# The forget gate's bias of an attention layer: added as extra matmul rows in place of a broadcast mask

## Chip, cores and metric

One core of a Trainium2 chip. The metric is device time in microseconds (us) of one execution; lower is better.

## The reference

A stack of four attention layers on x (1 x 256 x 1024, fp32), then a second block with a pooling and attention mixer and a large feed-forward part of 128 x 128 experts. The four layers are MLA, window attention, forget attention ("fox") and MLA again. Each ends with `x = layernorm(alpha * x + y)`. What the change touches is the third:

```python
h = x @ w_in                      # q, k, v: 16 heads of 64; 16 forget logits; gate
log_f = log_sigmoid(f_logit + b_f)
cum = cumsum(log_f, axis=1)       # 16 heads, 256 positions
s = einsum(q_blk, k) * 64 ** -0.5
s = s + c_q[..., :, None] - cum_t[:, :, None, :]     # + cum[query] - cum[key]
s = where(k_pos <= q_pos, s, -1e30)
p = softmax(s)
o = p @ v
return (o * silu(gate)) @ w_out
```

The query's own term is constant along a row of the softmax, so the kernel before leaves it out and adds only minus the key's cumulative sum.

## The kernel before

All engines run programs written out by hand, joined by semaphores. Weights come as one stream of chunks of 128 x 2048 fp32; SyncE loads them in half-chunks ("pieces", 512 KB) into four raw slots. Every piece is split into a high and a low part: ScalarE writes `w_hi` (L978), VectorE `w_lo` (L1231), into a ring of four; a raw slot is free for the next load when VectorE has split it. TensorE multiplies the three products of parts (L597 to L599). It may run up to four pieces behind the splits; a piece is split into a ring slot only when TensorE has used the one before in it.

The fox layer: q, the 16 forget logits, k, v and the first half of the gate are projected in this order. VectorE computes the log sigmoid and its cumulative sum along the free axis (`forget`, 16 rows, L1524 to L1527). GpSimd then stores minus the sum to HBM (L523), loads it back to all 128 partitions, three times 16 x 128 columns (L478, `arena<-x_spill`), and adds the causal mask to two of the three parts (L531). The result, `forget_mask`, is 128 x 16 x 3 x 128.

TensorE issues the scores of heads 0 and 1 (L684), then the second half of the gate, then the head loop (L730): in iteration i the scores of head i+1, the three transposes of the probabilities of head i-1 (L715) and the three output products of head i-2 (L725 to L727). The scores of one head are one 64-row matmul of 128x128 and one of 128x256; odd heads lie in the upper half of the 128 rows. Between them stand, in iterations 0, 5, 7, 9, 11 and 13, chunks of a product for a later block that reads the raw stream directly (`ada_chunk`, L661, "modulation chunk"). In an iteration i VectorE adds the mask to the scores of head i (`scale_mask`, L1342), takes the negated row maxima (L1346, L1347), and normalises and gates the outputs of head i-2 (`normalise`, L1359, L1366), with a sum of the modulation product (L1320) in iterations 8, 12 and 16. ScalarE does the exponentials (L1044) and copies the transposed probabilities (L1052). Before the loop VectorE splits the pieces up to the end of the gate's first half and four ahead, and then waits for the masks (`f_masked`, L1371). ScalarE evicts the gate with Silu (L1024).

The diff also uses two things that the kernel before already holds but never reads: the constant `headrow` (16 columns, one per head, with ones in rows h, 32+h, 64+h and 96+h) and the input `aug_in` (`forget_rows`: 128 x 2 x 256, ones in rows 0 to 15 and 64 to 79 of the first half, and in rows 32 to 47 and 96 to 111 of the second).

Of the kernel before, what the change touches and what calls it, by code (L numbers as in the profile page):

```python
# [22 lines left out]
P = 128  # L23
S = 256
# [144 lines left out]
def build(nc, x_in, stream, table_in, bands_in, ln_in, mla_norm_in, sinks_in, wf_in, bf_in, c_in, bada_in, g2_in,  # L169
          pool_w_in, pool_scale_in, aug_in, keys_in, x_spill, mod_rows, out):  # L170
    n_chunks = stream.shape[0]
    with ExitStack() as ctx:
# [3 lines left out]
        def sem(name):  # L176
            return ctx.enter_context(nc.semaphore(name))
# [46 lines left out]
        def bank_of(unit, part):  # L224
# [13 lines left out]
                    o=cut(8192, B, D))  # L238

        forget_mask = cut(11264, HEADS, 3, P)  # L240
# [139 lines left out]
        fox_loaded, moba_loaded, g2_loaded = sem("fox_loaded"), sem("moba_loaded"), sem("g2_loaded")  # L380
# [13 lines left out]
        f_abs, f_exp, f_ready = sem("f_abs"), sem("f_exp"), sem("f_ready")  # L394
        f_stored, f_spread, f_masked = sem("f_stored"), sem("f_spread"), sem("f_masked")
# [80 lines left out]
        def _(pool):  # L476
            def load(dst, src, signal):
                pool.dma_start(dst, src).then_inc(signal, 16)  # L478

            def rows(src):  # L480
                return src.partition_broadcast(P)
# [29 lines left out]
            for l in range(DEPTH):  # L511
# [8 lines left out]
                if layers[l]["kind"] == "fox":  # L520
                    sums = x_spill[0:2].rearrange("a b n -> (a b n)")
                    pool.wait_ge(f_ready, 1)
                    pool.dma_start(sums.rearrange("(h t) -> h t", t=S), forget[:, 0]).then_inc(f_stored, 16)  # L523
                    pool.wait_ge(f_stored, 16)
                    spread = sums.rearrange("(h t) -> h t", t=S).partition_broadcast(P)
                    for part, block in ((0, 0), (1, 0), (2, 1)):
                        load(forget_mask[:, :, part], spread[:, :, block * P:(block + 1) * P], f_spread)
                    pool.wait_ge(f_spread, 48)
                    own = const("causal")[:, 0:P].unsqueeze(1).broadcast_to([P, HEADS, P])
                    for part in (0, 2):  # L530
                        pool.tensor_tensor(forget_mask[:, :, part], forget_mask[:, :, part], own, ALU.add).then_inc(f_masked, 1)  # L531
# [46 lines left out]
        def _(pe):  # L578
# [97 lines left out]
            def scores(h, q, k):  # L676
# [11 lines left out]
            def first_scores(q, k):  # L688
                for h in range(2):
                    scores(h, q, k)  # L690
# [15 lines left out]
            def attention(heads, q, k, v, ada=0, late=(), beside=()):  # L706
# [23 lines left out]
                for i in range(heads + 2):  # L730
                    if ada and i == 0:
                        wait_put(pe, late[:1])
                        ada_chunk(0)
                    if beside and i == 2:
                        wait_put(pe, late)
                    if i != 1 and max(i + 1, 2) < heads:
                        scores(max(i + 1, 2), q, k)
# [14 lines left out]
            for L in layers:  # L752
# [48 lines left out]
                else:  # L801
# [15 lines left out]
                    first_scores(queries, keys)  # L817
                    project(L["gate"][1])
                    attention(HEADS, queries, keys, lambda h, b: attn["v"][:, b, HD * h:HD * (h + 1)],
# [391 lines left out]
        def _(dve):  # L1211
# [111 lines left out]
            def attention(heads, kind, scale, o, gate, ada=None, between=None, gate_ready=None, last_split=None,  # L1323
# [46 lines left out]
                if kind == "fox":  # L1370
                    dve.wait_ge(f_masked, 2)  # L1371
# [87 lines left out]
            for L in layers:  # L1459
# [52 lines left out]
                else:  # L1512
# [14 lines left out]
                    dve.tensor_scalar(z, t, -1.0, None, ALU.mult).then_inc(f_ready, 1)  # L1527
# [314 lines left out]
```

## Time and profile before

| | |
|---|---|
| median of 3 runs | 1749.12 us (1742.01 to 1758.67) |
| profiled execution, own time | 1749.12 us |
| its span | 1747.3 us |
| mean granted TensorE clock | 0.949 of full |
| busy: TensorE, VectorE, ScalarE, GpSimd | 92%, 69%, 49%, 4% |

Times of rows are microseconds from the start of the span; a mean or form of an instruction is in ns where marked. An engine's busy share counts its own instructions, not its waiting. "PEld" is TensorE's weight load, which runs beside its matmuls. An fp32 matmul that is not split into parts shows as two records, so the scores of one head are four. "Granted clock" is the share of full speed that TensorE was given: 1.00 is 2.4 GHz, 0.50 is 1.2 GHz. A row's bracket tells how long its engine had been idle and what ended that.

### The profile page before, as it was taken

How to read it: one execution, taken by the hardware profiler on the slowest of the kernel's cores; microseconds unless marked ns; L12 is line 12 of the kernel's file. 1: busy time of each engine (PE TensorE's matmuls, PEld its weight loads, DVE VectorE, ACT ScalarE, POOL GpSimd, SP SyncE). 2: the span in 40 equal slices, each digit the busy share in tenths (PEclk: the TensorE clock that was granted, in tenths of full speed). 3: DMA queues.
4: the chain of work that ended last, by engine and by line, in shares of the span. 5: the costliest groups of instructions: out<-in, count | busy, mean ns of one | idle time of the engine just before them, and what ended most of it. 6: DMA issues, size and time to landing. Idle time of an engine off the chain costs nothing.

```text
span 1747.3 us, 31092 instructions
## 1 busy us (share of the span) xinstructions
PE 1609.0 (92%) x10670; PEld 1382.6 (79%) x10670; DVE 1199.7 (69%) x2566; ACT 863.0 (49%) x1380; POOL 71.3 (4%) x93
## 2 busy tenths in 40 slices
PE   7888998898988986998789999899999999999996
PEld 6766866796667765876689999899999777778885
DVE  4775555655566656555656999788877999975554
ACT  4654354344435643445435666665555444445553
POOL 1110100102010200000000000000000000000000
PEclk9998998999789988998989999999999999999998
DMA  7543453456435454542544555544444444566552
GB/s 267 188 146 114 158 168 117 157 185 204 157 123 190 153 175 168 182 156 92 177 139 136 169 184 176 180 144 157 164 158 145 156 166 159 166 204 193 193 192 83
DMA packets 77445, 285.89 MB, mean 164 GB/s; under 512 B 9376, under 2 KB 9408, under 8 KB 76096
## 3 DMA queue, kind: packets, MB, share of 16 engines
q1 hardware_dynamic: 73280, 266.95, 46.3%
q0 software_dynamic: 4096, 18.04, 3.0%
q8 instruction: 40, 0.66, 0.2%
q14 instruction: 29, 0.24, 0.0%
HBM read 282.82 MB, written 2.14 MB: 163 GB/s over the span
## 4 chain that ended last, share of the span: by engine, by line
PE 75%; DVE 16%; ACT 4%; issue 3%; DMA 2%; DVEq 0%; ACTq 0%; POOLq 0%
PE banks L597 21%; PE banks L599 20%; PE banks L598 20%; DVE w_lo L1231 4%; PE banks L920 3%; PE banks L684 2%; PE banks L639 2%; PE banks L715 2%; DMA raw<-stream 2%; PE banks L661 1%; PE banks L727 1%; PE banks L726 1%; ACT scratch L1044 1%; DVE arena L1635 1%; ACT w_hi L978 1%
## 5 line engine op out<-in xcount | busy, mean ns | idle before, releaser
L1231 DVE TENSOR_TENSOR w_lo<-raw,w_hi 128x1024 fp32r<-128x1024 f32 x456 | 566.4, 1246 | 356.1 <-ACT w_hi L978 353.2
L978 ACT ACTIVATE w_hi<-raw 128x1024 fp32r<-128x1024 f32 x456 | 482.5, 1059 | 555.9 <-PE banks L599 520.1
L597 PE MATMUL banks<-w_hi,xT_hi 128*128 128x512 f32 (+2 forms) x1140 | 455.8, 400 | 17.7 <-DVE xT_lo L1263 8.8
L598 PE MATMUL banks<-w_lo,xT_hi 128*128 128x512 f32 (+2 forms) x1140 | 445.9, 391 | 0.0
L599 PE MATMUL banks<-w_hi,xT_lo 128*128 128x512 f32 (+2 forms) x1140 | 445.7, 391 | 0.0
L597 PE MATMUL banks<-xT_hi,w_hi 128*128 128x256 f32 x1360 | 393.4, 289 | 2.1 <-DVE arena L1283 1.2
L599 PE MATMUL banks<-xT_hi,w_lo 128*128 128x256 f32 x1360 | 387.3, 285 | 0.0
L598 PE MATMUL banks<-xT_lo,w_hi 128*128 128x256 f32 x1360 | 387.3, 285 | 0.0
L597 PEld LDWEIGHTS banks<-w_hi,xT_hi 128*128 128x128 f32 x1140 | 219.2, 192 | 64.2 <-issue 14.0
L597 PEld LDWEIGHTS banks<-xT_hi,w_hi 128*128 128x128 f32 x1360 | 263.7, 194 | 3.6 <-issue 3.6
L598 PEld LDWEIGHTS banks<-xT_lo,w_hi 128*128 128x128 f32 x1360 | 263.6, 194 | 0.0
L599 PEld LDWEIGHTS banks<-xT_hi,w_lo 128*128 128x128 f32 x1360 | 263.0, 193 | 0.0
L599 PEld LDWEIGHTS banks<-w_hi,xT_lo 128*128 128x128 f32 x1140 | 218.5, 192 | 45.7
L598 PEld LDWEIGHTS banks<-w_lo,xT_hi 128*128 128x128 f32 x1140 | 219.5, 193 | 41.2
L639 PE MATMUL banks<-kept,arena 128*128 128x128 f32 (+1 forms) x354 | 63.1, 345 | 73.2 <-DVEq L1453 25.0
L639 PEld LDWEIGHTS banks<-kept,arena 128*128 128x128 f32 (+1 forms) x354 | 53.4, 174 | 82.8 <-DVEq L1453 27.0
L1044 ACT ACTIVATE scratch<-scratch,neg_max 128x128 f32<-128x128 f32 (+1 forms) x144 | 64.0, 445 | 52.6 <-DVE neg_max L1347 52.4
L1690 DVE TENSOR_TENSOR scratch<-scratch 128x256 bf16<-128x256 bf16 x384 | 88.1, 284 | 0.0
L1024 ACT ACTIVATE arena<-banks 128x512 f32<-128x512 f32 (+3 forms) x80 | 45.0, 584 | 69.3 <-PE banks L599 45.5
L978 ACT ACT_TABLE_LOAD x32 | 41.1, 1283 | 61.4 <-PE banks L599 61.4
L684 PE MATMUL banks<-arena 64*128 64x128 f32 (+3 forms) x288 | 66.8, 364 | 2.0 <-issue 2.0
L920 PEld LDWEIGHTS banks<-scratch 128*128 128x128 bf16 x1536 | 53.0, 98 | 19.5 <-issue 16.7
(186 smaller groups left out, 1433.2 us busy)
## 6 DMA issues: line engine op xcount, KB each, us to landing
raw<-stream SPq DMA_DIRECT2D x504, 512.0 KB, 3.6
arena<-ln_in POOLq DMA_DIRECT2D x4, 1024.0 KB, 4.9
arena<-x_spill POOLq DMA_DIRECT2D x4, 1024.0 KB, 11.7
arena<-mod_rows POOLq DMA_DIRECT2D x2, 1536.0 KB, 7.6
arena<-g_in POOLq DMA_DIRECT2D x3, 512.0 KB, 7.9
arena<-x_in SPq DMA_DIRECT2D x1, 1024.0 KB, 5.1
arena<-bands_in POOLq DMA_DIRECT2D x1, 1024.0 KB, 5.1
arena<-keys_in POOLq DMA_DIRECT2D x1, 1024.0 KB, 5.0
```

The source lines that it names most:

```text
L597: pe.matmul(out, stationary[0], moving[0], start=first, stop=False, **k)
L598: pe.matmul(out, stationary[0], moving[1], start=False, stop=False, **k)
L599: return pe.matmul(out, stationary[1], moving[0], start=False, stop=last, **k)
L639: mm = pe.transpose(bank_of(unit, t // 2)[0:unit.width, (t % 2) * S + b * P:(t % 2) * S + (b + 1) * P], src[:, b, c:c + unit.width], ident)
L684: mm = pe.matmul(bank[:, cols[0]:cols[1]], qh[:, qb * P:(qb + 1) * P], kh[:, 0:n], start=(qb == 0), stop=True, skip_group_check=True)
L715: mm = pe.transpose(banks[:, 6, c * P:(c + 1) * P], probs[:, g % 2, c * P:(c + 1) * P], ident)
L920: mm = pe.matmul(banks[:, 4 + s % 2, t * HALF:(t + 1) * HALF], hot2[:, s % 2, t // 2, :, t % 2], hot1[:, s % 2, part, t // 2, :, t % 2], s ...
L978: act.activation(w_hi[:, s], half_raw(s), ACT.Copy).then_inc(piece_hi, 1)
L1024: act.activation(dst, src, fn).then_inc(evac_act, 1)
L1044: ins = act.activation(probs[:, g % 2, lo:hi], s_sb[:, g % 2, lo:hi], ACT.Exp, bias=neg_max[:, g % 4, b:b + 1], accum_out=row_sum[:, g % 4 ...
L1231: dve.tensor_tensor(w_lo[:, s], half_raw(s), w_hi[:, s].bitcast(F32), ALU.subtract).then_inc(piece_lo, 1)
L1690: ins = dve.tensor_tensor(hot1[:, s % 2, part], match1, picks[2 + part].broadcast_to(mine), ALU.mult)
```

## The change

The mask is no longer built. Instead the forget bias comes out of TensorE. VectorE writes 8 times the sum and minus 8 times the sum (the scores are later multiplied by 1/8) into rows beside the ones of `aug`, once for each half of the 128 rows; for each head it multiplies the query side by the head's column of `headrow` (`head_rows`, 48 x 256), which keeps only that head's rows, and TensorE adds two matmuls over 48 rows to the scores of each head. So both terms, of the query and of the key, are now added. `scale_mask` takes the plain causal mask. The constant rows are loaded once, in layer 0.

```diff
+        attn = dict(..., aug=cut(13056, 2, S))
+        aug = cut(13568, 2, S)
-        forget_mask = cut(11264, HEADS, 3, P)
# GpSimd
-                if layers[l]["kind"] == "fox":
-                    pool.wait_ge(f_ready, 1)
-                    pool.dma_start(sums.rearrange("(h t) -> h t", t=S), forget[:, 0]).then_inc(f_stored, 16)
-                    pool.wait_ge(f_stored, 16)
-                    for part, block in ((0, 0), (1, 0), (2, 1)):
-                        load(forget_mask[:, :, part], spread[:, :, block * P:(block + 1) * P], f_spread)
-                    pool.wait_ge(f_spread, 48)
-                    for part in (0, 2):
-                        pool.tensor_tensor(forget_mask[:, :, part], forget_mask[:, :, part], own, ALU.add).then_inc(f_masked, 1)
+                if l == 0:
+                    load(aug.rearrange("p a n -> p (a n)"), aug_in, aug_loaded)
# TensorE, scores(h)
+                if fox:
+                    pe.wait_ge(aug_ready, h + 1)
                 for cols, qb, n in (((0, P), 0, P), ((P, 3 * P), 1, 2 * P)):
                     mm = pe.matmul(bank[:, cols[0]:cols[1]], qh[:, qb * P:(qb + 1) * P], kh[:, 0:n],
-                                   start=(qb == 0), stop=True, skip_group_check=True)
+                                   start=(qb == 0), stop=not fox, skip_group_check=True)
+                    if fox:
+                        r = HD * (h % 2)
+                        mm = pe.matmul(bank[:, cols[0]:cols[1]], attn["aug"][r:r + 48, h % 2, qb * P:(qb + 1) * P],
+                                       aug[r:r + 48, 1, 0:n], start=False, stop=True, skip_group_check=True)
# VectorE, attention
+                def head_rows(h):
+                    if h >= 2:
+                        dve.wait_ge(scores_full, g0 + h - 1)
+                    r = HD * (h % 2)
+                    dve.tensor_scalar(attn["aug"][r:r + 48, h % 2], aug[r:r + 48, 0], const("headrow")[r:r + 48, h:h + 1], None,
+                                      ALU.mult).then_inc(aug_ready, 1)
                 def scale_mask(h):
                     g = g0 + h
+                    if kind == "fox" and h + 1 < heads:
+                        head_rows(h + 1)
                     dve.wait_ge(scores_full, g + 1)
...
-                        added = forget_mask[:, h].rearrange("p c n -> p (c n)") if kind == "fox" else const("causal")
-                        ins = dve.scalar_tensor_tensor(out=s_sb[:, g % 2], in0=raw_scores, scalar=scale, in1=added,
+                        ins = dve.scalar_tensor_tensor(out=s_sb[:, g % 2], in0=raw_scores, scalar=scale, in1=const("causal"),
...
                 if kind == "fox":
-                    dve.wait_ge(f_masked, 2)
+                    head_rows(0)
# VectorE, after the scan
-                    dve.tensor_scalar(z, t, -1.0, None, ALU.mult).then_inc(f_ready, 1)
+                    dve.wait_ge(aug_loaded, 16)
+                    for r in (0, HD):
+                        note(dve.tensor_scalar(aug[r + 32:r + 32 + HEADS, 0], t, 8.0, None, ALU.mult))
+                        note(dve.tensor_scalar(aug[r:r + HEADS, 1], t, -8.0, None, ALU.mult))
+                    settle()
```

## Rows read from the trace of the kernel before

**Rows 1.** The page: the chain's shares of the span by engine.
```profile
PE 75%; DVE 16%; ACT 4%; issue 3%; DMA 2%; DVEq 0%; ACTq 0%; POOLq 0%
```

**Rows 2.** Chain that ended last, 405 to 490 us: start, us, what.
```profile
425.35 5.33 DMA raw<-stream
...
432.64 1.58 PE banks L684 x4
```

**Rows 3.** Timeline of GpSimd: start, us, engine line op, [idle before, released by].
```profile
408.48 10.13 POOL L531 TENSOR_TENSOR arena<-arena 128x2048 f32<-128x2048 f32 x2 [19.17 <-DMA arena<-x_spill]
```

**Rows 4.** Timeline of VectorE, 374 to 428 us.
```profile
383.04 0.28 DVE L1527 TENSOR_SCALAR arena<-arena 16x256 f32<-16x256 f32 x1
385.73 1.23 DVE L1231 TENSOR_TENSOR w_lo<-raw,w_hi 128x1024 fp32r<-128x1024 f32 x1 [1.27 <-ACT w_hi L978]
409.89 10.94 DVE L1231 TENSOR_TENSOR w_lo<-raw,w_hi 128x1024 fp32r<-128x1024 f32 x3 [2.63 <-ACT w_hi L978]
420.75 0.55 DVE L1342 SCALAR_TENSOR_TENSOR scratch<-banks,arena 128x384 f32<-128x384 f32 x1
```

**Rows 5.** Timeline of TensorE and ScalarE around the first scores.
```profile
411.73 0.93 PE L684 MATMUL banks<-arena 64*128 64x128 f32 x8
413.39 1.06 ACT L978 ACTIVATE w_hi<-raw 128x1024 fp32r<-128x1024 f32 x1
419.75 0.51 PE L597 MATMUL banks<-w_hi,xT_hi 128*128 128x512 f32 x1 [1.42 <-DVE w_lo L1231]
423.02 1.06 ACT L978 ACTIVATE w_hi<-raw 128x1024 fp32r<-128x1024 f32 x1 [3.59 <-DMA raw<-stream]
425.56 1.08 ACT L1024 ACTIVATE arena<-banks 128x512 f32<-128x512 f32 x2 [1.49 <-PE banks L599]
```

**Rows 6.** The same timeline, the first modulation chunk before the head loop.
```profile
430.72 1.92 PE L661 MATMUL banks<-raw,c_col 128*32 128x512 f32 x4 [1.41 <-DMA raw<-stream]
```

**Rows 7.** The same, the loop at the lower clock level.
```profile
434.26 0.56 DVE L1342 SCALAR_TENSOR_TENSOR scratch<-banks,arena 128x384 f32<-128x384 f32 x1 [7.80 <-PE banks L684]
434.98 1.65 PE L684 MATMUL banks<-arena 64*128 64x128 f32 x4
438.56 1.65 PE L684 MATMUL banks<-arena 64*128 64x128 f32 x4
...
447.30 1.93 PE L661 MATMUL banks<-raw,c_col 128*32 128x512 f32 x8
```

**Rows 8.** The same, the loop at full clock.
```profile
456.05 0.92 PE L684 MATMUL banks<-arena 64*128 64x128 f32 x4
458.00 0.92 PE L684 MATMUL banks<-arena 64*128 64x128 f32 x4
458.57 0.68 DVE L1320 SCALAR_TENSOR_TENSOR arena<-banks,arena 128x512 f32<-128x512 f32 x1
458.84 1.06 PE L661 MATMUL banks<-raw,c_col 128*32 128x512 f32 x8
462.96 0.92 PE L684 MATMUL banks<-arena 64*128 64x128 f32 x4
463.13 0.47 DVE L1366 SCALAR_TENSOR_TENSOR arena<-banks,row_sum,arena 128x64 f32<-128x64 f32 x2 [0.36 <-PE banks L727]
463.53 0.55 DVE L1342 SCALAR_TENSOR_TENSOR scratch<-banks,arena 128x384 f32<-128x384 f32 x1
```

**Rows 9.** Windows: stretch, us, busy of PE, PEld, DVE, ACT, POOL, clock, DMA.
```profile
418.60:430.70 12.10, 6.83 (x28) 4.60 (x28) 7.79 (x11) 6.12 (x13) 0.01 (x1) 1.00 0.64 206
430.70:451.20 20.50, 20.48 (x72) 13.10 (x72) 7.25 (x23) 7.02 (x22) 0.00 (x0) 0.50 0.31 96
451.20:471.70 20.50, 20.46 (x141) 13.48 (x140) 14.91 (x53) 10.87 (x40) 0.00 (x0) 1.00 0.61 206
```

**Rows 10.** Timeline of the window-attention layer: scores of heads 0 and 1.
```profile
228.66 1.57 PE L684 MATMUL banks<-arena 64*128 64x128 f32 x8
```

**Rows 11.** Windows of the window-attention layer, columns as in rows 9.
```profile
255.00:258.00 3.00, 3.00 (x19) 1.78 (x13) 0.79 (x5) 1.66 (x6) 0.00 (x0) 0.73 0.82 281
```

More of the change, by code:

```diff
@@ L237, in build @@
         attn = dict(qT=cut(0, KD, S), kT=cut(2048, KD, S), v=cut(4096, B, D), gate=cut(6144, B, D),
-                    o=cut(8192, B, D))
-        forget_mask = cut(11264, HEADS, 3, P)
+                    o=cut(8192, B, D), aug=cut(13056, 2, S))
+        aug = cut(13568, 2, S)
         forget = cut(10240, 3, S)[0:HEADS]
@@ L379, in build @@
         piece_hi, piece_lo, hidden_hi, hidden_lo = sem("piece_hi"), sem("piece_lo"), sem("hidden_hi"), sem("hidden_lo")
-        fox_loaded, moba_loaded, g2_loaded = sem("fox_loaded"), sem("moba_loaded"), sem("g2_loaded")
+        fox_loaded, moba_loaded, g2_loaded, aug_loaded = sem("fox_loaded"), sem("moba_loaded"), sem("g2_loaded"), sem("aug_loaded")
         piece_landed = [sem(f"piece_landed{s}") for s in range(RAW * CK // PK)]
@@ L393, in build @@
         out_full, out_taken = sem("out_full"), sem("out_taken")
-        f_abs, f_exp, f_ready = sem("f_abs"), sem("f_exp"), sem("f_ready")
-        f_stored, f_spread, f_masked = sem("f_stored"), sem("f_spread"), sem("f_masked")
+        f_abs, f_exp, aug_ready = sem("f_abs"), sem("f_exp"), sem("aug_ready")
         c_loaded, mod_stored, mod_loaded = sem("c_loaded"), sem("mod_stored"), sem("mod_loaded")
@@ L519, in _ @@
                     load(ada_sum[i][0:1], bada_in[:, n * COLS:(n + 1) * COLS], bada_loaded)
-                if layers[l]["kind"] == "fox":
-                    sums = x_spill[0:2].rearrange("a b n -> (a b n)")
-                    pool.wait_ge(f_ready, 1)
-                    pool.dma_start(sums.rearrange("(h t) -> h t", t=S), forget[:, 0]).then_inc(f_stored, 16)
-                    pool.wait_ge(f_stored, 16)
-                    spread = sums.rearrange("(h t) -> h t", t=S).partition_broadcast(P)
-                    for part, block in ((0, 0), (1, 0), (2, 1)):
-                        load(forget_mask[:, :, part], spread[:, :, block * P:(block + 1) * P], f_spread)
-                    pool.wait_ge(f_spread, 48)
-                    own = const("causal")[:, 0:P].unsqueeze(1).broadcast_to([P, HEADS, P])
-                    for part in (0, 2):
-                        pool.tensor_tensor(forget_mask[:, :, part], forget_mask[:, :, part], own, ALU.add).then_inc(f_masked, 1)
                 if layers[l]["kind"] == "mla":
@@ L674, in ada_rows, with scores @@
                         mm.then_inc(unit_full, 1)
-            def scores(h, q, k):
+            def scores(h, q, k, fox=False):
                 g = heads_done[0] + h
@@ L682, in scores, with first_scores @@
                 qh, kh = q(h), k(h)
+                if fox:
+                    pe.wait_ge(aug_ready, h + 1)
                 for cols, qb, n in (((0, P), 0, P), ((P, 3 * P), 1, 2 * P)):
                     mm = pe.matmul(bank[:, cols[0]:cols[1]], qh[:, qb * P:(qb + 1) * P], kh[:, 0:n],
-                                   start=(qb == 0), stop=True, skip_group_check=True)
+                                   start=(qb == 0), stop=not fox, skip_group_check=True)
[3 more added lines that the diff above has]
+                                       aug[r:r + 48, 1, 0:n], start=False, stop=True, skip_group_check=True)
                 mm.then_inc(scores_full, 1)
-            def first_scores(q, k):
+            def first_scores(q, k, fox=False):
                 for h in range(2):
-                    scores(h, q, k)
+                    scores(h, q, k, fox)
             half_taken = []
@@ L704, in project_half, with attention @@
                     drop_piece(mm)
-            def attention(heads, q, k, v, ada=0, late=(), beside=()):
+            def attention(heads, q, k, v, fox=False, ada=0, late=(), beside=()):
                 g0 = heads_done[0]
@@ L736, in attention @@
                     if i != 1 and max(i + 1, 2) < heads:
-                        scores(max(i + 1, 2), q, k)
+                        scores(max(i + 1, 2), q, k, fox)
                     if ada and i == 5:
@@ L816, in _ @@
                     keys = lambda h: attn["kT"][HD * (h % 2):HD * (h % 2 + 1), h // 2]
-                    first_scores(queries, keys)
+                    first_scores(queries, keys, True)
                     project(L["gate"][1])
-                    attention(HEADS, queries, keys, lambda h, b: attn["v"][:, b, HD * h:HD * (h + 1)],
+                    attention(HEADS, queries, keys, lambda h, b: attn["v"][:, b, HD * h:HD * (h + 1)], fox=True,
                               ada=ADA_CHUNKS, late=L["late"])
```

## The prediction

> **What bounds the kernel now.** I read the page first: TensorE holds 75% of the chain that ended last, VectorE 16% [rows 1]. The change touches one stage of one layer, so I read the rest there: the attention of the forget layer ("fox", third of four), from about 383 to 481 us. The chain of waits of that stage [rows 2] has two parts. Before the head loop it runs through the weight stream and VectorE: slow weight splits on VectorE [rows 4], a transfer of 5.33 us, then TensorE. From 430.7 us on it is TensorE alone: scores, transposes, scores, transposes, up to the end of the heads. The timeline shows why. Inside the loop one head takes 1.95 us from scores to scores at full clock [rows 8], 3.58 us at the lower level [rows 7], with no gap on TensorE: it is the bound. The table by windows gives the level: 0.50 (1.2 GHz) from 430.7 to 451.2 us, 1.00 (2.4 GHz) from there to 471.7, TensorE busy in 20.5 of 20.5 us in both [rows 9]. Ahead of the fall TensorE had been busy 6.83 of 12.10 us.
>
> **What goes.** GpSimd no longer writes the sums out, reads them back to all partitions and adds the causal mask: 19.17 us of waiting for the transfers, then 10.13 us in two 128x2048 adds [rows 3]. None of this is waited for directly: the masks are ready at 418.6 us, the first use starts at 420.75 [rows 4]. Its price is indirect. The adds lie over VectorE's weight splits: three of them take 10.94 us, where one takes 1.23 us in quiet times [rows 4]. TensorE waits 1.42 us for one of them [rows 5]. The late splits also make later transfers late (a transfer into the ring starts when VectorE has freed its slot): ScalarE waits 3.59 us for one, and the second half of the first modulation chunk (L661) comes at 430.72, TensorE idle 1.41 us before it [rows 5, 6]. The 3 MB read back no longer crowd the stream, but TensorE ran without a gap while they did, so I cost that at nothing.
>
> **What comes, in front of the stage.** The four small VectorE operations after the scan replace one of 0.28 us for 16x256 (L1527); VectorE then has 1.27 us of idle time before its next split [rows 4], which hides some 0.8 us, and four split pieces lie ahead of TensorE if it does not. Zero. The load of the constant rows is queued on GpSimd in layer 0, whose next work there waits for much later events. Zero.
>
> **The first scores.** Before, TensorE runs both first heads at 411.73 at once and goes on with the gate product [rows 5]. Now they wait for the head rows, which VectorE makes only after it has left its splits: the last of these waits for ScalarE, whose pass over that piece runs 413.39 to 414.45, behind two Silu evictions [rows 5]; then 1.23 on VectorE, 0.28 for the rows and 0.16 for the hand-over (L1342 ends 434.82, L684 starts 434.98 [rows 7]). With ScalarE some 0.3 to 0.5 us earlier, as its data land earlier, TensorE stands still for about 4.0 us. The first scores grow from 0.86 to about 1.5 us. The gate product ran from 412.6 (0.86 after 411.73) to 425.5 (its eviction starts at 425.56 [rows 5]), 12.9 us with the 1.42 of waiting and the restart; 10.9 to 11.4 without. So it ends near 428.1 instead of 425.5: 2.6 us late. But splits run at 1.23 again, so the two halves of the modulation chunk land by about 426 and 429.5, and the loop's first scores (432.6 before [rows 2]) start near 430.9 (first half of the chunk at 428.1, second when landed, 1.0 us). Net -1.7 us; bounds -2.5 (data at once) and +2.6 (nothing given back).
>
> **The extra products.** Each head gets two more matmuls over 48 rows, 128x128 and 128x256, with the same columns, in the row half of its head. The trace has no 48-row form. The nearest row: in the window-attention layer two heads in the same half (eight records) take 1.57 us, one head (four records) 0.92 [rows 10, 8], so 0.65 us for two more matmuls at full clock, 1.3 at half. The lower bound is near zero: heads 0 and 1 of this layer, in different halves, take 0.93 together [rows 5]; the upper is a whole head's 0.85. I take 0.65, as the halves are the same.
>
> **The new wait in the loop.** This carries the prediction. The scores of head i+1 need the rows of head i+1; VectorE makes these at the top of its iteration i, behind the normalisation of head i-3 (L1366), which waits for the outputs of head i-3 (L727). These are the last work of TensorE's previous iteration. So TensorE stops after every head until VectorE has answered; queued behind its wait are the scores, and all transposes and outputs after them. The price from one pair of heads [rows 8]: TensorE starts the next scores at 462.96, VectorE starts normalising at 463.13 (0.17 later) and its next instruction starts at 463.53 (0.40 on); the head rows stand there, 0.28, and 0.16 for the hand-over: 1.0 us, 1.1 at half clock. It falls on heads 4 to 15, twelve times. The modulation sum (L1320, 0.68 less the 0.07 by which such pairs overlap [rows 8]) lies in that path twice: 1.2 us. The lower bound is zero if VectorE's part were somehow hidden; the upper 1.3, with a row operation as long as a 128x384 one (0.55). The Trainium skill has a table (VectorE: DVE Perf Modes, "The TRN2 errata") by which a 256-element fp32 operation in a double mode takes 58 + 128 cycles, an estimate of 0.19 us against the 0.28 of the row, and the sum would be 1 us smaller; the trace's number is used.
>
> VectorE does not become the bound: 1.7 us of work per head, 2.0 with the rows, under a period of 3.6. The weight split between heads 3 and 4 (1.22 us) ends before the outputs that it precedes.
>
> **The sum.** Full clock: the old period 1.95 (scores 0.85, from 458.00 to 458.84; transposes and outputs 1.1 [rows 8]), products 0.65, wait 1.0: 3.6 us per head. Lower level: 3.58+1.3+1.1 = 6.0, of which scores 2.9, transposes 0.8 (432.6 to 434.98 less 1.58 [rows 2, 7]). The stretch from the third head's scores to the end of the last ones took 39.1 us before (432.6 to 471.7 [rows 2, 9]) and holds fourteen heads, two without the wait, and five modulation chunks (1.0 or 1.9 each [rows 7, 8]). How long TensorE is at the lower level decides. Before, it fell at 430.7 and rose at 451.2, behind the loop's first modulation chunk (447.3 [rows 7]). Taking the same fall and the same place of the rise: 2.9+0.8+4.9+6.0+6.0+7.9 = 28.5 us, then nine heads at 3.6 less the last one's 1.1, four chunks 4.0, the sums 1.2: 36.5. Together 65.0, or +25.9. With -1.7: 1749.1+24.2 = 1773.3 us. The profiled execution's own time is 1749.12 (span 1747.3), which is also the median of the runs shown.
>
> **Rivals.**
> - A, full clock throughout. For it: TensorE's idle time at 425 to 431 us, ahead of the fall [rows 6, 9], mostly goes. 1.5+0.4+2.6+12x3.6-1.1+5.0+1.2 = 52.8, +13.7-1.7: 1761 us.
> - C, lower level throughout. For it: TensorE is now idle a quarter of each head, and at the lower level before, fully busy, it still took 20.5 us to rise; in the window-attention layer it fell in mid-loop though its heads ran with small gaps only (a mean of 0.73 in one stretch [rows 11]). Against: there it rose again at once. 2.9+0.8+4.9+12x6.0-2.0+9.5+1.2 = 89.3, +50.2-1.7: 1798 us. The Trainium skill says that "the default state is throttled, and activity releases the throttle" (TensorE: Matmul & The Clock Gate, Part 1), by which a loop with more idle time would stay low: this is C, with its 1798 us.
> - D, the other side: not slower. One mechanism: the rows are ready before TensorE wants them. Then the loop is fourteen heads at 2.6 with no gap and, without the wait for data ahead of it, at full clock: 1.5+0.4+2.6+12x2.6-1.1+5.0 = 39.6, +0.5-1.7: 1748 us. It decides where VectorE's rows come less than 0.1 us after the outputs; the rows of 463 us put them at 1.0, so little speaks for it.
> - E, GpSimd's work did not cost anything and the head start is lost: +2.6 in place of -1.7 on any of the above, 1777 on mine.
>
> **Chances.** Mine (lower level for 15 to 45 us of the loop) with E 0.46, A 0.28, C 0.18, D 0.08. A measurement of this kernel can tell about 1% (17.5 us) from no change. Slower by over 1% means above 1766.6: mine and C, 0.64 less a little for the lower edge, 0.62; within 1%: A, most of D and that edge, 0.34; faster 0.04. My case's own range is 1766 to 1784; the range from A with a small margin to C is 1757 to 1800.
>
> **What would show it.** The chain of the loop alternates TensorE L684, VectorE L1366, and the new row operation. TensorE idles about 1.0 us before the scores of each head from the fifth on, released by the head rows; 4 us before the first scores; L1231 never over 1.3 us between 409 and 420; scores of a head near 1.5 us at full clock. Wrong if TensorE has no gap before L684 in the loop, or if the 48-row products cost under 0.3 us per head. The size is wrong if the level is not 0.50 for about 28 us from 431 on.

## The result and the profile after

| | before | after |
|---|---|---|
| median of the compared runs | 1751.4 us (1742.0 to 1758.7) | 1797.3 us (1794.5 to 1799.9) |
| profiled execution, span | 1749.1, 1747.3 us | 1797.6, 1795.8 us |
| third head's scores start | 432.6 us | 433.9 us |
| from there to the end of the last scores | 39.1 us | 81.8 us |
| transposes of the attention's output start | 481.0 us | 526.0 us |

The ratio is 1.0265, 95% interval [1.0211, 1.0319]: slower. The forecast was 1773 us (1757 to 1800). The direction and the range hold, but the measured change, 46 us against the median of the same comparison, is about twice the forecast one (24 us).

Of the 48.5 us by which the span grew, the head loop holds 42.7, its start 1.3, the way from the last scores to the transposes of the attention's output (L639 before, L627 after; "the turn" below) 0.9; the remaining 3.6 lie behind it, in stages that the change does not touch. Of the 1.3, 0.5 arise even before VectorE's scan of the forget logits, which starts at 382.33 us before and at 382.79 after. The page has one entry that was hardly there before, the idle time ahead of the main scores: 2.0 us before, 19.5 after (L674 in the kernel after; columns: busy us, mean ns, idle before it and who ended it):

```profile
PE 76%; DVE 15%; ACT 4%; issue 3%; DMA 1%; DVEq 0%; ACTq 0%; POOLq 0%
...
L674 PE MATMUL banks<-arena 64*128 64x128 f32 (+3 forms) x288 | 73.8, 379 | 19.5 <-DVE arena L1328 17.5
```

The new row operation L1328 is the releaser. Its own line in the trace, and the thirteen waits on it:

```profile
L1328 DVE TENSOR_SCALAR arena<-arena x16: 334/346/355, 415.5 to 512.4; 48x256 f32<-48x256 f32 x16
...
  PE banks L674: 17.5, 13
```

One wait stands ahead of the first scores. The timeline of the kernel after there (start, duration, idle before it in brackets) shows what [rows 4, 5] show of before:

```profile
414.36 1.23 DVE L1225 TENSOR_TENSOR w_lo<-raw,w_hi 128x1024 fp32r<-128x1024 f32 x1 [2.46 <-ACT w_hi L972]
415.50 0.73 DVE L1328 TENSOR_SCALAR arena<-arena 48x256 f32<-48x256 f32 x2
...
415.98 0.46 PE L674 MATMUL banks<-arena 64*128 64x128 f32 x2 [3.73 <-DVE arena L1328]
```

The other twelve are in the loop. This is the chain of waits over one head, the part that in [rows 7, 8] was TensorE alone (start, duration, what):

```profile
446.89 0.76 PE banks L674 x2
447.65 0.43 PE banks L678 x2
448.07 0.85 PE banks L674 x2
448.93 0.85 PE banks L678 x2
449.78 0.83 PE banks L709 x3
...
451.36 0.44 PE banks L721 x2
...
451.89 0.13 DVE arena L1370
...
452.09 0.28 DVE arena L1370
452.37 0.26 DVE arena L1328
452.63 0.14 issue
452.77 0.76 PE banks L674 x2
```

The period is 452.77 - 446.89 = 5.88 us. Scores with their 48-row products (L674, L678) take 2.9, transposes and outputs (L709 to L721) 2.0; then TensorE stands while VectorE normalises the head before (L1370), makes the rows (L1328), and hands over. The same steps at either level, and one behind the modulation sum (timeline of TensorE):

```profile
452.77 0.76 PE L674 MATMUL banks<-arena 64*128 64x128 f32 x2 [0.98 <-DVE arena L1328]
...
478.95 0.76 PE L674 MATMUL banks<-arena 64*128 64x128 f32 x2 [1.58 <-DVE arena L1328]
...
486.84 0.46 PE L674 MATMUL banks<-arena 64*128 64x128 f32 x2 [1.12 <-DVE arena L1328]
...
488.32 0.55 PE L709 MATMUL banks<-kept,scratch 128*128 128x128 f32 x3
```

The wait is 0.98 to 1.13 us, 1.58 with the sum; the scores take 1.48 us at 2.4 GHz (486.84 to 488.32). All of that is near the forecast. What is not is the clock (windows of the kernel after: the loop, a stretch of the gate product, then three stretches inside the loop; columns as in [rows 9]):

```profile
433.91:515.75 81.84, 67.66 (x265) 47.30 (x263) 27.27 (x91) 22.74 (x75) 0.00 (x0) 0.57 0.26 87
417.50:424.30 6.80, 6.80 (x18) 4.88 (x16) 2.50 (x7) 0.28 (x1) 0.00 (x0) 0.50 0.11 42
437.94:458.42 20.48, 17.39 (x64) 12.74 (x65) 6.96 (x22) 5.59 (x19) 0.00 (x0) 0.50 0.24 78
458.42:461.84 3.42, 2.31 (x16) 1.81 (x16) 2.07 (x7) 1.00 (x4) 0.00 (x0) 1.00 0.87 309
461.84:485.73 23.89, 20.20 (x76) 13.70 (x75) 6.42 (x22) 5.37 (x18) 0.00 (x0) 0.50 0.18 55
```

A mean of 0.57 over the loop is 71 us at 0.50 and 11 at 1.00. Before, it was at 0.50 for 18.6 us of the loop. The course differs too. Before, the level fell ahead of the loop, rose after 20.5 us and held to the loop's end. After, it falls 4 us into the loop and rises at 458.4 us, behind the first modulation chunk, as forecast, but the rise lasts only 3.4 us, with TensorE busy 2.31 of 3.42 us; a second rise at 485.7 us lasts as long. The gate product, at 1.00 before, also runs 6.8 us at 0.50, from 1.5 us after the end of the 3.73 us in which TensorE stood.

### The profile page after: what moved, and what is told of

Read it like the earlier page. It is cut to its first block, busy times and chain, and to the rows that moved or that the text cites. A ratio compares the mean times of both kernels' runs of the same rounds, so it can differ in the third digit from the quotient of the medians.

```text
span 1795.8 us, 31252 instructions
## 1 busy us (share of the span) xinstructions
PE 1645.5 (92%) x10734; PEld 1410.9 (79%) x10734; DVE 1199.2 (67%) x2585; ACT 864.6 (48%) x1380; POOL 57.7 (3%) x88
## 4 chain that ended last, share of the span: by engine, by line
PE 76%; DVE 15%; ACT 4%; issue 3%; DMA 1%; DVEq 0%; ACTq 0%; POOLq 0%
PE banks L585 21%; PE banks L586 20%; PE banks L587 20%; DVE w_lo L1225 4%; PE banks L914 3%; PE banks L674 2%; PE banks L627 2%; PE banks L709 2%; PE banks L649 1%; PE banks L721 1%; PE banks L720 1%; ACT scratch L1038 1%; PE banks L678 1%; PE banks L719 1%; DVE arena L1370 1%
## 5 line engine op out<-in xcount | busy, mean ns | idle before, releaser
L1225 DVE TENSOR_TENSOR w_lo<-raw,w_hi 128x1024 fp32r<-128x1024 f32 x456 | 559.3, 1230 | 366.1 <-ACT w_hi L972 363.2
L585 PEld LDWEIGHTS banks<-w_hi,xT_hi 128*128 128x128 f32 x1140 | 220.1, 193 | 62.9 <-issue 14.4
L627 PE MATMUL banks<-kept,arena 128*128 128x128 f32 (+1 forms) x354 | 64.2, 349 | 73.3 <-DVEq L1457 25.0
L627 PEld LDWEIGHTS banks<-kept,arena 128*128 128x128 f32 (+1 forms) x354 | 54.1, 176 | 83.1 <-DVEq L1457 27.0
L1370 DVE SCALAR_TENSOR_TENSOR arena<-banks,row_sum,arena 128x64 f32<-128x64 f32 x128 | 30.4, 279 | 91.9 <-PE banks L721 91.3
L674 PE MATMUL banks<-arena 64*128 64x128 f32 (+3 forms) x288 | 73.8, 379 | 19.5 <-DVE arena L1328 17.5
```

What stands on the lines that cost most here:

```text
L585: pe.matmul(out, stationary[0], moving[0], start=first, stop=False, **k)
L627: mm = pe.transpose(bank_of(unit, t // 2)[0:unit.width, (t % 2) * S + b * P:(t % 2) * S + (b + 1) * P], src[:, b, c:c + unit.width], ident)
L1225: dve.tensor_tensor(w_lo[:, s], half_raw(s), w_hi[:, s].bitcast(F32), ALU.subtract).then_inc(piece_lo, 1)
L1370: ins = dve.scalar_tensor_tensor(out=o[:, b, h * HD:(h + 1) * HD], in0=src, scalar=r[:, b:b + 1], in1=gate[:, b, h * HD:(h + 1) * HD], op0 ...
```

## The experiments

The reading to be tested: the waits themselves are worth about 13 us, and the rest is that TensorE stays at its lower level while it is interrupted once a head. The rivals: the 48-row products are dearer than they look; the wait ahead of the first scores starts a low stretch that the loop then only inherits; GpSimd's removed work was worth something after all. Beside the runs e1 to e12 the kernel before has a median of 1757 to 1759 us; beside the kernel after it had 1751.4, so a difference between 1797.3 and a run below is uncertain by these 6 us. They go with the clock: in the 69 runs of the kernel before that stand beside e1 to e12 the time runs from 1743.8 us at a mean granted clock of 0.955 to 1766.8 at 0.936, most near 1757 at 0.945, while its profiled execution had 1749.1 us at 0.949. "Loop" is the time from the start of the third head's first score matmul to the start of the last head's last one, "level low" the time at 0.50 between the third head's scores and the turn, "period" that of a head without a modulation chunk, all of the profiled execution; two values of a period are those at the higher and at the lower level.

| run | us, median | ratio to before, 95% | loop, us | period, us | level low, us |
|---|---|---|---|---|---|
| before | 1757 | | 38.8 us | 1.95 / 3.58 | 24.6 us |
| after | 1797.3 | 1.0265 [1.0211, 1.0319] | 80.4 | 5.88 | 81.2 |
| e1 all rows early | 1748.0 | 0.9967 [0.9937, 0.9996] | 39.4 | 2.60 | 3.7 |
| e2 waits, no products | 1779.0 | 1.0133 [1.0082, 1.0184] | 63.0 | 2.97 / 4.60 | 56.6 |
| e3 neither | 1739.9 | 0.9906 [0.9879, 0.9934] | 32.3 | 1.95 | 6.6 |
| e4 four fillers | 1766.6 | 1.0053 [1.0028, 1.0079] | 53.6 | 3.63 | 0.6 |
| e5 rows two heads ahead | 1754.0 | 0.9998 [0.9967, 1.0029] | 39.3 | 2.60 | 5.0 |
| e6 first rows early | 1792.9 | 1.0211 [1.0190, 1.0232] | 81.5 | 5.89 | 80.7 |
| e7 one filler | 1787.5 | 1.0184 [1.0122, 1.0247] | 65.6 | 3.62, then 5.89 | 35.8 |
| e8 before, no additions | 1740.9 | 0.9908 [0.9878, 0.9939] | 32.1 | 1.94 | 6.9 |
| e9 mask by matmul | 1777.0 | 1.0104 [1.0069, 1.0140] | 62.9 | 4.13 | 70.0 |
| e10 two fillers | 1770.9 | 1.0084 [1.0046, 1.0121] | 54.9 | 3.63 | 7.7 |
| e11 additions on VectorE | 1742.0 | 0.9904 [0.9877, 0.9930] | 31.5 | 1.94 | 7.0 |
| e12 mask and two fillers | 1769.7 | 1.0066 [1.0047, 1.0086] | 56.7 | 5.09, then 2.83 | 35.2 |

### e1, e2, e3: waits and products apart

e1: the changed kernel with all sixteen head rows made right after the scan, in eight slots, between VectorE's splits of the v pieces.

```diff
-                    o=cut(8192, B, D), aug=cut(13056, 2, S))
+                    o=cut(8192, B, D), aug=cut(14336, 8, S))
...
+                    for u, n in zip(L["v"] + L["gate"][:1], (8, 8, 0)):
+                        for k in range(4):
+                            split_ahead(u.pieces_done - 4 + k)
+                            head_rows(n // 4)
+                        evacuate_only(u)
+                        split_ahead(u.pieces_done)
```

> The changed kernel with both new waits taken away: the rows of all sixteen heads are made between the splits of the v pieces, long before the first scores, in slots of their own. Theory (the wait is the cause, and it works mostly through TensorE's clock level): TensorE has no gap in the head loop, a head takes 2.6 us at full clock (1.95 + 0.65), the level is 1.00 for most of the loop; 1745 to 1762 us. Rival (the extra products are the cause, and pull the level down themselves): a head stays at 4.9 us at level 0.50, 14 heads and the chunks are 78 us where the kernel before took 39; about 1785 to 1790 us.

e2: the changed kernel without the 48-row products, the waits kept. e3: e1 without the products, so neither waits nor products. Both leave the forget bias out of the scores.

```diff
-                    if fox:
-                        r = HD * (h % 2)
-                        mm = pe.matmul(bank[:, cols[0]:cols[1]], attn["aug"][r:r + 48, h % 2, qb * P:(qb + 1) * P],
-                                       aug[r:r + 48, 1, 0:n], start=False, stop=True, skip_group_check=True)
```

> The changed kernel with the 48-row products left out (so the forget bias is missing from its scores) but all waits for head rows kept. Theory: the wait of 1.0 us per head alone is enough to hold the level at 0.50; a head takes 3.58 + 1.1 = 4.7 us, the loop 75 us against 39 before: about 1785 us. Rival (the products pull the level down, the wait costs only itself): level 1.00 for most of the loop, 12 waits of 1.0 us: 1758 to 1765 us.

> The changed kernel without products and without waits for them (the forget bias is missing): what is left of the change is that GpSimd's broadcast and adds are gone. Theory: VectorE's splits take 1.23 us each, TensorE does not wait in the gate product, the modulation chunk's data come earlier; if the level does not fall ahead of the loop, 8 us more are saved: 1738 to 1750 us. Rival (GpSimd's work cost nothing): as the kernel before, 1751 us. Against e1 it gives the price of the products: 14 x 0.65 = 9 us at full clock.

Measured: e1 1748.0 us, e2 1779.0, e3 1739.9. e1 and e3 lie in the ranges of their theories; e2 is 6 us below its theory's 1785, as its trace has both levels, and far above its rival. The windows of e1 and of after over the same stretch:

```profile
450.00:470.00 20.00, 19.25 (x133) 13.80 (x131) 12.21 (x43) 8.44 (x32) 0.00 (x0) 1.00 0.47 166
```
```profile
450.00:470.00 20.00, 16.92 (x71) 11.10 (x71) 5.83 (x21) 4.43 (x15) 0.00 (x0) 0.59 0.15 53
```

In 20 us e1 runs 133 matmul records, after 71. The products are in both, so they alone do not bring the lower level. Their price is e1 less e3: 8.0 us, and by the traces 2.60 - 1.95 = 0.65 us a head at the higher level and 5.88 - 4.60 = 1.28 at the lower (after and e2). The waits without the products (e2 less e3) cost 39 us, with them (after less e1) 49. And e3, which differs from the kernel before by GpSimd's work gone (and by the rows that VectorE still makes), is 17 us faster than it. The prediction had 4.3 us for that (the -1.7 of its start in place of rival E's +2.6), and e8 looks at it.

### e4, e7, e10: work added to the loop

The changed kernel, waits and all, with n more matmuls of 512 columns into an unused PSUM bank behind the outputs of each head: four, one and two.

```diff
                     if i >= 2:
                         outputs(i - 2)
+                        if fox and i < heads - 1:
+                            for _ in range(4):
+                                pe.matmul(banks[:, spare], xT_hi[:, 0, 0:P], xT_hi[:, 0:2], start=True, stop=True, skip_group_check=True)
```

> The changed kernel, with four more 512-column matmuls after the outputs of each head (their result goes to a PSUM bank that nobody reads), 0.9 us of work at full clock in the place where TensorE waits for head rows. It adds work and takes nothing away. Theory (the loss is mostly the clock level, and that falls because TensorE idles): the level stays at 1.00, a head takes 3.6 to 3.8 us instead of 5.9, about 1762 to 1770 us. Rival (the level is not the cause, or does not hang on the idle time): 1797 us or more.

> The changed kernel with one added 512-column matmul a head (0.21 us at the higher level) in place of the four that held the level. If any added work that shortens TensorE's idle time is enough: no lower level in the loop, periods of 3.6 us (the wait still sets them, the matmul lies in it), 1757 to 1767 us. If one is too little: the lower level for most of the loop, periods of 6.1 to 6.3 us, 1798 to 1802 us, slower than the changed kernel itself by the matmul's own 0.43 us at the lower level times twelve or less.

> The changed kernel with two added 512-column matmuls a head, between the one that gave 1787.5 us (the level fell again behind the modulation chunks) and the four that gave 1767 us. If the level depends on how little TensorE idles in each period: it falls later or for less than with one, 1762 to 1775 us. If four were needed: as with one, 1785 us or more.

Measured: with four 1766.6 us, two 1770.9, one 1787.5, none 1797.3. Work that nobody uses makes the kernel up to 31 us faster. The timeline and a window of e4:

```profile
447.79 1.18 PE L744 MATMUL banks<-xT_hi 128*128 128x512 f32 x4
449.10 0.46 PE L674 MATMUL banks<-arena 64*128 64x128 f32 x2
```
```profile
450.00:470.00 20.00, 19.20 (x116) 13.11 (x115) 9.56 (x35) 7.24 (x25) 0.00 (x0) 1.00 0.48 159
```

The fillers lie where TensorE waited anyway: they end 0.13 us before the scores that the rows release (447.79 + 1.18 = 448.97, 449.10), and the period is 3.63 us, the forecast full-clock period. So e4 is the case "all waits, higher level": against e5 (no waits in the loop, 2.60) a wait costs 1.03 us a head, twelve times 12.4 us. The remaining 31 us between e4 and after (26.8 in the loops of the two traces) are the level. e7 falls between its two expectations, and its runs spread (1775.8 to 1797.3); its trace shows both levels, with the fall at 467.7 us, in a modulation chunk:

```profile
447.00:467.00 20.00, 15.65 (x99) 10.60 (x99) 10.37 (x36) 6.39 (x24) 0.00 (x0) 1.00 0.40 138
470.00:490.00 20.00, 18.38 (x65) 12.76 (x64) 6.02 (x21) 4.43 (x15) 0.00 (x0) 0.50 0.27 94
```

TensorE counts as busy for less of the stretch at the higher level (15.65 of 20 us) than at the lower (18.38), since a matmul at 0.50 takes longer; the record counts (99 and 65) say what was done. e10 comes out in the first of its two cases, with 7.7 us at 0.50. e4 has nothing at 0.50 in the loop and only the last 0.6 us before the turn.

### e5, e6: the two places of the wait

e5: rows made two heads ahead, the wait before the first scores kept. e6: the rows of the first two heads made right after the scan, the waits in the loop kept.

```diff
 # e5
...
-                    dve.tensor_scalar(attn["aug"][r:r + 48, h % 2], aug[r:r + 48, 0], const("headrow")[r:r + 48, h:h + 1], None,
+                    dve.tensor_scalar(attn["aug"][r:r + 48, h // 2 % 2], aug[r:r + 48, 0], const("headrow")[r:r + 48, h:h + 1], None,
...
-                    if kind == "fox" and h + 1 < heads:
-                        head_rows(h + 1)
+                    if kind == "fox" and h + 2 < heads:
+                        head_rows(h + 2)
...
 # e6, after the scan
+                    for h in range(2):
+                        r = HD * h
+                        dve.tensor_scalar(attn["aug"][r:r + 48, h], aug[r:r + 48, 0], const("headrow")[r:r + 48, h:h + 1],
+                                          None, ALU.mult).then_inc(aug_ready, 1)
```

> The changed kernel with each head's scaled rows made two heads ahead (the rows have two slots for each half of the partitions), so that in the loop they are ready when TensorE comes to them; the first scores still wait for the first rows behind VectorE's splits, as in the changed kernel. If the twelve waits in the loop are what keeps TensorE at the lower level: no wait for the rows from the third head on, a period of 2.6 us at the higher level, the loop from the third head's scores to the last 38 to 42 us, 1750 to 1758 us. If the wait ahead of the first scores starts the lower level and the products alone keep it: periods of about 4.8 us through the loop, 67 us, 1780 us or more.

> The changed kernel with the rows of the first two heads made right after the scan, so that the first scores wait for nothing new; the waits inside the loop are kept. If the waits in the loop are the cause: first scores near 412 us, third head's near 428, periods near 5.9 us at the lower level for most of the loop, 1788 to 1796 us, only some 5 us off the changed kernel. If the first wait is what sets the level for all that follows: periods of 3.6 us at the higher level, loop 50 us, 1760 us.

Measured: e5 1754.0 us, e6 1792.9. The first scores in e5, then a window of e6:

```profile
419.83 0.76 PE L674 MATMUL banks<-arena 64*128 64x128 f32 x2 [3.73 <-DVE arena L1328]
```
```profile
450.00:470.00 20.00, 16.79 (x63) 11.92 (x59) 6.02 (x21) 4.43 (x15) 0.00 (x0) 0.50 0.31 105
```

e5 has the 3.73 us wait and a low stretch of 10.2 us in the gate product, yet its loop runs at the higher level with periods of 2.60; e6 has no such wait and its loop is at 0.50 from 437.0 us on without a break (71.7 us). The loop does not inherit its level: taking its own waits away is worth 43 us (after less e5). The first wait is worth 6.0 us (e5 less e1) or 4.4 (after less e6) in medians, and 8.4 or 7.1 from the scan to the turn in the traces.

### e8, e11: what GpSimd's work had cost

e8: the kernel before without GpSimd's two additions, its transfers kept. e11: a full kernel, in which VectorE makes the additions while it has nothing else to do.

```diff
 # GpSimd, e8 and e11
-                    for part in (0, 2):
-                        pool.tensor_tensor(forget_mask[:, :, part], forget_mask[:, :, part], own, ALU.add).then_inc(f_masked, 1)
 # VectorE, e11
+                    def masks_and_splits():
+                        split_ahead(L["gate"][1].pieces_done - 1)
+                        own_masks(2, HEADS)
...
+                    dve.wait_ge(f_spread, 48)
+                    own_masks(0, 2)
```

> The kernel before, without GpSimd's two additions of the causal part (its transfers are kept, VectorE waits for them; the forget heads' scores then lack the causal mask in their own block). If the additions slow VectorE's splits beside them: the split of 128 x 1024 near 1.23 us each again, first scores of the loop some 4 us earlier, 1748 to 1753 us. If the transfers are the disturbance: splits as slow as before, 1757 us, no change.

> The kernel before in full, but VectorE makes the two additions of the causal part: those of the first two heads before it scales their scores, those of the other fourteen (two operations of 128 x 1792) right behind the splits of the gate's second half, in the 7.8 us in which it idles ahead of the third head. If the cost of GpSimd's additions lay in what VectorE's splits lost beside them: splits of 1.23 us, head periods of 1.95 us from the fourth head on, 1739 to 1746 us, faster than the kernel before. If the additions themselves or their 4.5 us on VectorE are what costs: the third head's scores late by 4 us and the level low after them, 1755 us or more.

Measured: e8 1740.9 us, e11 1742.0, against 1757 and 1759 for the kernel before beside them. First the row of 10.94 us of [rows 4] and the additions of [rows 3] taken apart, in the kernel before (VectorE, VectorE, GpSimd, GpSimd):

```profile
409.89 4.25 DVE L1231 TENSOR_TENSOR w_lo<-raw,w_hi 128x1024 fp32r<-128x1024 f32 x1 [2.63 <-ACT w_hi L978]
414.07 5.63 DVE L1231 TENSOR_TENSOR w_lo<-raw,w_hi 128x1024 fp32r<-128x1024 f32 x1
408.48 4.58 POOL L531 TENSOR_TENSOR arena<-arena 128x2048 f32<-128x2048 f32 x1 [19.17 <-DMA arena<-x_spill]
413.03 5.59 POOL L531 TENSOR_TENSOR arena<-arena 128x2048 f32<-128x2048 f32 x1
```

Two splits were slow, and each ended 1.1 us after an addition did (414.14 after 413.06, 419.70 after 418.62): nearly a split's own 1.23 us, as if it had stood until the addition was over. The third took 1.21 us. Now VectorE in e8, in the same stretch, and in e11:

```profile
408.59 1.23 DVE L1228 TENSOR_TENSOR w_lo<-raw,w_hi 128x1024 fp32r<-128x1024 f32 x1 [2.11 <-ACT w_hi L975]
411.71 2.48 DVE L1228 TENSOR_TENSOR w_lo<-raw,w_hi 128x1024 fp32r<-128x1024 f32 x2 [1.89 <-ACT w_hi L975]
```
```profile
417.87 0.75 DVE L1530 TENSOR_TENSOR arena<-arena 128x256 f32<-128x256 f32 x2
...
425.90 3.95 DVE L1530 TENSOR_TENSOR arena<-arena 128x1792 f32<-128x1792 f32 x2
430.72 0.56 DVE L1339 SCALAR_TENSOR_TENSOR scratch<-banks,arena 128x384 f32<-128x384 f32 x1 [0.87 <-ACT scratch L1041]
```

With the transfers kept, a split takes 1.23 us; it was the additions that slowed the splits, and their removal is worth 16.5 us (10.7 to 21.4 by the interval), more than the 4 to 9 us that the expectation allowed. The two traces have to be compared from a common point, as e8 comes to this layer 2.3 us later. From the start of the scan (382.33 and 384.60 us) to the third head's scores e8 is 6.2 us shorter (44.1 against 50.2), and 6.7 in the loop (38.8 to 32.1), where the stretch at 0.50 right at the loop's start is gone. That makes 12.7 us to the turn; the rest of the 16.5 is not placed, and the profiled execution of before was 8 us under its median in these comparisons. On VectorE the same additions take 0.75 + 3.95 = 4.7 us, against 10.13 on GpSimd [rows 3]. They end at 429.85 us, just after the third head's scores start (429.7) and 0.87 us before VectorE takes these up, and cost nothing measurable: e11 less e8 is 1 us. e11 computes the full result and is the fastest full kernel tried: 1% faster than before (0.9904, [0.9877, 0.9930]), 3% than after.

### e9, e12: low with TensorE never idle

e9: the kernel before, the additions replaced by two products a head of a bf16 identity with a bf16 mask. e12: e9 with two fillers a head.

```diff
+                    if fox:
+                        mm = pe.matmul(bank[:, 2 * qb * P:(2 * qb + 1) * P], ident16, own16, start=False, stop=True,
+                                       skip_group_check=True)
```

> The kernel before in full, but the causal part of the forget heads' own blocks is no longer added by GpSimd: TensorE adds it in the bank, by two products a head of a bf16 identity with a bf16 mask (128 columns each, both cast by VectorE before the queries' evacuations). If the cost of GpSimd's work was its two additions beside VectorE's splits: splits of 1.23 us, first scores near 414 us, head periods 0.1 to 0.2 us over the 1.94 us without the additions, 1740 to 1747 us, faster than the kernel before and than the changed one. If the added bf16 products cost like the 48-row products (0.65 us a head), or a low level comes back: 1750 us or more.

> The kernel of the mask by matmul, whose TensorE was busy through the whole loop and yet at the lower level (periods of 4.13 us), with two added 512-column matmuls a head as in the kernel of two fillers. If idling behind a wait is what the lower level comes from: no wait is here to be filled, so the level stays low and the fillers only cost, periods of 5.0 us, 1785 to 1790 us. If dense matmuls in the period hold or bring back the higher level whatever the waits: periods of 3.6 to 3.7 us, loop 55 to 57 us, 1766 to 1772 us, faster than without them.

Measured: e9 1777.0 us, e12 1769.7. Timeline and window of e9:

```profile
451.82 0.79 PE L682 MATMUL banks<-arena 64*128 64x128 f32 x2
452.54 0.29 PE L685 MATMUL banks<-arena 128*128 128x128 bf16 x1
452.76 1.22 PE L682 MATMUL banks<-arena 64*128 64x256 f32 x2
453.91 0.29 PE L685 MATMUL banks<-arena 128*128 128x128 bf16 x1
```
```profile
450.00:470.00 20.00, 20.00 (x76) 12.46 (x75) 7.10 (x25) 5.90 (x20) 0.00 (x0) 0.50 0.31 106
```

It is the second of the two cases, 30 us above the first. The products cost more than thought: the period at 0.50 is 4.13 us against 3.58 before, 0.28 us a product. But the larger part is that e9 stays at 0.50 for 78.5 us from 435.4 on, and TensorE is busy in 20.00 of 20.00 us there. So a wait is not needed for the level to stay low. e12 shows it from the other side:

```profile
450.00:470.00 20.00, 20.00 (x73) 11.53 (x71) 4.88 (x18) 4.51 (x16) 0.00 (x0) 0.50 0.17 60
470.00:490.00 20.00, 20.00 (x123) 11.99 (x124) 10.95 (x38) 8.04 (x29) 0.00 (x0) 1.00 0.47 158
```

With the fillers the low stretch lasts 30.7 us and then ends, and the kernel is 7 us faster than without them although it does more: the total of the expectation's second case, but with a loop of two parts, periods of 5.09 us and then of 2.83, rather than 3.6 throughout. What these runs show is narrower than the reading they began with: in this loop a wait per head is enough to keep the level low for most of the time, and not necessary for it. Why e1 holds the level with the 48-row products and e9 loses it with two bf16 products is open. A short gap at the loop's start does not tell them apart: from 432 to 436 us, ahead of its fall, e9 was busy 3.50 of 4.00 us, and e3, busy 3.41 in the same window, stays at 1.00. Also open is why before rose after 20.5 us at 100% busy and e9 did not.

## Why the prediction was right, and where it was wrong

The kernels make a chain in which each differs from the next by about one step. In medians: before 1757.4; without the additions 1740.9 (-16.5); without the transfers too, but with early rows, 1739.9 (-1.0); products 1748.0 (+8.0); the first wait 1754.0 (+6.0); the waits in the loop 1797.3 (+43.3, of another comparison). That is 40 us in all, where the compared runs of before and after give 46. The profiled executions, each measured from the start of the scan to the turn (98.7, 86.0, 85.6, 93.1, 101.4, 143.2 us), give the same chain as -12.7, -0.4, +7.5, +8.4 and +41.8: 44.5 in all.

- **The failed step** is "How long TensorE is at the lower level decides", where I took the same fall and the same place of the rise as before: 28.5 us low, 65.0 us for the loop. The trace has 71 us low and 81.8 us. The fall came 4 us into the loop instead of ahead of it. The rise came where forecast, behind the loop's first modulation chunk, but was lost again after 3.4 us, and so was the next. The rise in before was that of a fully busy loop and could say nothing of one in which TensorE stands for a sixth of each head. Rival C, the lower level throughout, has the mechanism, and I gave it only 0.18, with the quick rise in the window-attention layer as the argument against it. That its 1798 us meet the measured 1797 so closely is partly luck: its loop of 89.3 us is 7.5 too long, as 11 us of the loop ran at 1.00, and this makes up for a start that is 3.0 too early and 4.5 us of growth behind the loop (0.9 and 3.6) that it had at nothing. The quoted rule of the Trainium skill (TensorE: Matmul & The Clock Gate, Part 1) that activity releases the throttle pointed the right way: after and e4 agree with it, 71 us low without added work, 0.6 with. e9 does not agree with it: TensorE is busy in 20.00 of 20.00 us there and stays at 0.50, and there the measurement decides.
- **The new wait in the loop** was right: 1.0 us forecast, 0.98 to 1.13 measured ten times, and 1.58 twice, behind the modulation sum: 13.8 us against 13.2 forecast; 1.03 us each by e4 against e5. Its chain is the forecast one. The period at the lower level was 5.88 us (6.0), at the higher 3.63 (3.6). Only the head rows were mis-sized: 0.334 to 0.355 us against 0.28 from a 16x256 row. The estimate of 0.19 us from the Trainium skill (VectorE: DVE Perf Modes, "The TRN2 errata") was further off; the measurement decides.
- **The extra products** were right: 0.65 us a head forecast and measured, fourteen heads 9.1 us, 8.0 in medians. Only the first two heads were mis-sized: with the products they take 2.1 us in e1 (412.04 to 414.10), against about 1.5 forecast and 0.86 before.
- **The first scores**: the stop was 3.73 us (about 4.0). The net at the loop's start was forecast at -1.7 us and is +1.3 (+0.9 from the scan on). What was left out is that TensorE, after this stop, fell to 0.50 for 6.8 us in the gate product. The two terms of the start are larger than thought and cancel: the third head's scores start at 426.9 us in e1, 5.7 earlier than before, and at 433.9 with the wait.
- **GpSimd's work** was costed through the start alone (4.3 us, within the -1.7). It was worth 16.5 us. I had seen the slow splits, but followed them only to the first modulation chunk; that the stretch at 0.50 which begins there would go with them stood in rival A alone. The transfers at nothing were right (e3 less e8: -1.0). Rival E, that GpSimd's work cost nothing, is refuted by e8.
- **Errors that met**: against the kernel before, the loop was under-costed by 16.8 us, the start by 3.0 and the stages behind by 4.5, 24 in all. But the loop's 16.8 hides two larger errors of opposite sign: the loop without any wait would have been at 1.00 throughout (e1), so the waits cost about 42 us there (81.8 less e1's 40.1) where the forecast gave them 25.4 (65.0 less rival D's 39.6); and the gain from GpSimd's work was put at 4.3 us, against 12.7 to 16.5. That the total stayed inside the range is partly luck.
- **Rival D**, rows ready in time, is what e1 and e5 build: 1748 us worked out, 1748.0 and 1754.0 measured; its loop of 39.6 us is right (40.1 and 40.0), the exact total in part luck, since the kernel before had a median of 1757 beside them.

## What to carry to other kernels

Before a wait is put into a tight TensorE loop, price it at both clock levels, and take the lower one for the whole loop as a main case, not a tail: here each wait of 1.0 us cost 3.6 us (43 us over twelve). Have operands made an iteration earlier, with one more slot, so that the answer of the slower engine is never on the way from head to head. And look at what a helper engine's long operation does to its neighbours: 10 us of GpSimd additions that nobody waited for cost 13 to 16 us, and the same additions in VectorE's idle time cost nothing measurable.

## What was not expected of the hardware

- Useless matmuls made the kernel faster: four of 512 columns a head, 1797 to 1767 us.
- Beside two 128x2048 additions on GpSimd (4.58 and 5.59 us) two of VectorE's 128x1024 splits took 4.25 and 5.63 us instead of 1.23, and each ended 1.1 us after an addition ended; the transfers that filled the same mask, kept in e8, slow none.
- A 128x128 bf16 product between two f32 ones takes 0.28 us at the lower level. The loop with two of them a head (e9) is at 0.50 for 78.5 us with TensorE busy throughout the window shown, and the same loop without them (e8) ran at 1.00.
- The runs of one kernel differ by as much as some effects here: before 1742 to 1767 us, e5 1749 to 1771, e7 1776 to 1797, and their time goes with the granted clock (before: 0.955 at 1743.8 us, 0.936 at 1766.8; e7: 0.945 at 1775.8, 0.931 at 1797.3).
